# Chunk-by-chunk stage heads, an earlier token load, squares summed on VectorE and a last half in quarters, in an encoder block on eight cores

**Trace summary.** How to read it: one execution, slowest core, us unless ns; L and a number is a source line. 1 busy time by engine, 2 the same in 40 slices (tenths; PEclk the granted TensorE clock), 3 DMA queues, 4 the chain that set the end, 5 groups by cost and what they waited for, 6 DMA issues and landing times.

```text
span 1556.2 us, 20021 instructions; the slowest of 8 cores (1549.1 to 1556.2 us)
## 1 busy us (share of the span) xinstructions
PE 1499.5 (96%) x7312; PEld 661.8 (43%) x7312; DVE 508.2 (33%) x824; ACT 452.6 (29%) x671; POOL 66.5 (4%) x129
## 2 busy tenths in 40 slices
PE   5799999999999999999999999999999999999996
PEld 2244444444443344444444444444433344444442
DVE  2221222311266565311223312112466455211113
ACT  2312211211337733312222311111356534111111
POOL 0000000000000000000000000000000000000000
PEclk9899999999999999999999999999999999999998
DMA  9573244998842343643264993244421433433323
GB/s 169 162 129 57 52 75 84 183 179 141 131 71 42 55 75 61 136 81 54 50 129 76 188 211 62 52 75 88 79 55 29 78 69 72 82 68 58 66 39 108
DMA packets 31391, 142.85 MB, mean 92 GB/s; under 512 B 2752, under 2 KB 3136, under 8 KB 20800
## 3 DMA queue, kind: packets, MB, share of 16 engines
q0 software_dynamic: 18000, 115.09, 42.8%
q1 hardware_dynamic: 13296, 26.48, 5.3%
HBM read 248.25 MB, written 8.39 MB: 165 GB/s over the span
## 4 chain that ended last, share of the span: by engine, by line
PE 90%; DMA 3%; DVE 3%; ACT 2%; issue 2%; DVEq 0%; POOL 0%; SPq 0%; ACTq 0%; POOLq 0%
PE ps L382 82%; PE ps L788 3%; PE ps L702 2%; DMA xs<-xT 2%; PE ps L398 2%; PE ps L750 1%; DMA ring<-wst 1%; DVE hs L412 1%; DVE xs L412 1%; DVE areg L803 1%; ACT ftmp L762 0%; ACT L406 0%; DVE areg L412 0%; ACT Pt L762 0%; ACT areg L674 0%
## 5 line engine op out<-in xcount | busy, mean ns | idle before, releaser
L382 PE MATMUL ps<-hs,ring 128*128 128x512 bf16 x3808 | 839.3, 381 | 15.3 <-DVE hs L412 13.1
L382 PEld LDWEIGHTS ps<-hs,ring 128*128 128x128 bf16 x3808 | 373.7, 98 | 469.4 <-issue 24.9
L382 PE MATMUL ps<-areg,ring 128*128 128x512 bf16 x2144 | 486.8, 379 | 4.7 <-ACT areg L674 2.9
L382 PEld LDWEIGHTS ps<-areg,ring 128*128 128x128 bf16 x2144 | 209.7, 98 | 258.9 <-issue 10.5
L479 DVE TENSOR_TENSOR areg<-ftmp,ps 128x512 bf16<-128x512 f32 x198 | 135.8, 687 | 539.8 <-PE ps L382 502.8
L477 ACT ACTIVATE ftmp<-ps 128x512 f32<-128x512 f32 x198 | 118.2, 597 | 514.9 <-PE ps L382 513.9
L394 ACT ACTIVATE sqt<-xs 128x512 bf16<-128x512 f32 x120 | 74.5, 628 | 365.0 <-DVE xs L489 304.7
L489 DVE SCALAR_TENSOR_TENSOR xs<-ps,xs 128x512 f32<-128x512 f32 x72 | 49.6, 690 | 254.8 <-PE ps L382 254.8
L316 POOL DMA_DIRECT2D ring<-wst x125 | 66.3, 531 | 1427.0 <-PE ps L382 1114.5
L398 PE MATMUL ps<-sqt,ones_bf 128*128 128x512 bf16 x144 | 53.9, 392 | 20.1 <-ACT sqt L394 19.9
L412 DVE SCALAR_TENSOR_TENSOR hs<-xs,cvt,rtmp 128x512 bf16<-128x512 f32 x80 | 54.4, 745 | 45.7 <-ACT rtmp L408 45.7
(11 more groups left out here) (56 smaller groups left out, 457.5 us busy)
## 6 DMA issues: line engine op xcount, KB each, us to landing
ring<-wst POOLq DMA_DIRECT2D x81, 1024.0 KB, 9.8
ring<-wst POOLq DMA_DIRECT2D x40, 704.0 KB, 7.5
outT<-xs SPq DMA_DIRECT2D x16, 512.0 KB, 12.6
xs<-xT SPq DMA_DIRECT2D x3, 2048.0 KB, 24.1
areg<-xT SPq DMA_DIRECT2D x3, 1536.0 KB, 12.8
xs<-xT SPq DMA_DIRECT2D x8, 512.0 KB, 13.7
ring<-wst POOLq DMA_DIRECT2D x2, 512.0 KB, 9.9
biasT<-bt SPq DMA_DIRECT2D x1, 1024.0 KB, 8.9
```

The costliest lines, as they stand in the source:

```text
L382: ins = t.matmul(out_ap, l, r, start=(i == 0), stop=(i == n - 1))
```

**Timings so far.**

| | before |
|---|---|
| Time, median of 3 runs | 1558.64 us (1558.02 to 1559.19) |
| Time of the profiled execution | 1557.7 us |
| Its span, slowest core (all cores 1549.1 to 1556.2) | 1556.2 us |
| TensorE matmuls busy | 1499.5 us (96%) |
| VectorE busy | 508.2 us (33%) |
| ScalarE busy | 452.6 us (29%) |
| Ones matmuls (L398) | 144, 53.9 us busy |
| TensorE behind squares (L398 <- ACT sqt) | 19.9 us, 9 times |
| Moved by the DMA queues | 142.85 MB |

**Reference program.**

```python
def rmsnorm(x, g):
    xf = x.astype(jnp.float32)
    y = xf * lax.rsqrt(jnp.mean(xf * xf, axis=-1, keepdims=True) + EPS)
    return (y * g.astype(jnp.float32)).astype(x.dtype)

def swiglu(x, w_gate, w_up, w_down):
    return (jax.nn.silu(x @ w_gate) * (x @ w_up)) @ w_down
...
        x = x + 0.5 * swiglu(rmsnorm(x, ffn1_norm[l]), ffn1_w_gate[l], ffn1_w_up[l], ffn1_w_down[l])
        h = rmsnorm(x, mix_norm[l])
        u = h @ w_in[l]                                                  # (B, S, IN_WIDTH)
...
        y_pool = pool_mixer(u_pool, pool_w[l], pool_scale[l]) @ w_branch_pool[l]     # (B, S, D)
        y_attn = chunk_attention(q, k, v, rel_bias[l]) @ w_branch_attn[l]           # (B, S, D)
        gates = jax.nn.sigmoid(h @ w_gate[l] + b_gate[l]).reshape(b, s, N_BRANCHES, d)
        merged = gates[:, :, 0] * y_pool + gates[:, :, 1] * y_attn
        x = x + merged @ w_out[l]
        x = x + 0.5 * swiglu(rmsnorm(x, ffn2_norm[l]), ffn2_w_gate[l], ffn2_w_up[l], ffn2_w_down[l])
    return rmsnorm(x, final_norm)
```

**Modification.** Six things change. The first matmul group of a gate-and-up stage, of two parts of the input projection and of a down projection is issued in pieces (`mm_stepped`), each waiting for its own chunks. The second half's first tokens are loaded after slot 0. In 11 norms the squares of chunks 0 to 5 are added in float32 on VectorE, split into a bfloat16 part and its remainder, and summed by two ones matmuls, with chunks 6 and 7 as before; the other 7 norms keep eight. In the attention two pieces of the gate matmuls are put ahead of the first scores, the pooling maps use banks 6 and 7 alone, and the bank rotation begins again at 0 behind it. In the last super-tile's last half, the last three output chunks, the norm and the store go in two parts of 256 tokens, after the queued work has been put out. One delay of a queued ones matmul goes from 2 to 1.

```diff
         def load_first_a1():
             for kp in range(4):
                 P.op("sp", dma_fn(xs[:, 2 * kp:2 * kp + 2, 512:1024], xTv[:, 2 * kp:2 * kp + 2, 1024:1536]),
-                     reads=[B_ring[1]], writes=[B_x[2 * kp][1], B_x[2 * kp + 1][1]], dma=f"xa{kp}")
+                     reads=[B_ring[0]], writes=[B_x[2 * kp][1], B_x[2 * kp + 1][1]], dma=f"xa{kp}")
...
+        def mm_stepped(out_ap, pairs, common, each, bank, cuts):
+            n = len(pairs)
+            cuts = [0] + list(cuts) + [n]
+            for lo, hi in zip(cuts[:-1], cuts[1:]):
+                def fn(t, lo=lo, hi=hi):
+                    ins = None
+                    for i in range(lo, hi):
+                        l, r = pairs[i]
+                        ins = t.matmul(out_ap, l, r, start=(i == 0), stop=(i == n - 1))
+                    return ins
+                P.op("pe", fn, reads=common + each[lo:hi], writes=[B_bank[bank]])
...
+        sq_free = [None] * NSQ
+
+        def take_sq():
+            qi = nxt("sq", NSQ)
+            while any(it[1] is sq_free[qi] for it in late):
                 late.pop(0)[1]()
-            qi = nxt("sq", NSQ)
+            return qi
+
+        def put_late(qi, n, fn):
+            sq_free[qi] = fn
+            late.append((n, fn))
...
+        def norm_sum(src, sbuf, kc, b, lag, acc, st, done=None):
+            aap, abuf = acc
+            if kc == 0:
+                P.op("act", (lambda e: e.activation(out=aap, in_=src, func=AF.Square)), reads=[sbuf], writes=[abuf])
+                return
+            qi = take_sq()
+            P.op("act", (lambda e: e.activation(out=sqt[:, qi, :], in_=src, func=AF.Square)),
+                 reads=[sbuf], writes=[B_sq[qi]])
+
+            def once(key, fn):
+                def run():
+                    if key not in st:
+                        st[key] = True
+                        fn()
+                return run
+
+            def ones(rhs, rbuf, start, stop):
+                P.op("pe", (lambda t: t.matmul(bank_ap(b), ones_bf[:], rhs, start=start, stop=stop)),
+                     reads=[rbuf, B_ones], writes=[B_bank[b]])
+
+            def add():
+                P.op("dve", (lambda e: e.tensor_tensor(out=aap, in0=aap, in1=sqt[:, qi, :], op=ALU.add)),
+                     reads=[B_sq[qi]], writes=[abuf])
+
+            if kc < 5:
+                put_late(qi, 2, add)
+            elif kc == 5:
+                low = aap[:, 0:256].bitcast(BF16)
+
+                def split():
+                    add()
+                    P.op("dve", (lambda e: e.tensor_copy(out=sqt[:, qi, :], in_=aap)),
+                         reads=[abuf], writes=[B_sq[qi]])
+                    P.op("dve", (lambda e: e.tensor_tensor(out=low, in0=aap, in1=sqt[:, qi, :], op=ALU.subtract)),
+                         reads=[B_sq[qi]], writes=[abuf])
+
+                def both():
+                    st["split"]()
+                    ones(sqt[:, qi, :], B_sq[qi], True, False)
+                    ones(low, abuf, False, False)
+                st["split"] = once("splitdone", split)
+                st["both"] = once("bothdone", both)
+                late.append((2, st["split"]))
+                put_late(qi, 4, st["both"])
+            else:
+                def last():
+                    st["both"]()
+                    if kc == 7:
+                        st["six"]()
+                    ones(sqt[:, qi, :], B_sq[qi], False, kc == 7)
+                    if kc == 7:
+                        done()
+                if kc == 6:
+                    st["six"] = once("sixdone", last)
+                    put_late(qi, lag + 1, st["six"])
+                else:
+                    put_late(qi, lag + 1, last)
...
-        def fed_norm(s, lags, then):
+        def fed_norm(s, lags, then, summed=True, quarters=False):
+            st = {}
+
             def feed(m):
                 def done():
                     norm_stat(NB[s], s)
                     then(s)
-                norm_square(xs_ap(m, s), B_x[m][s], m, NB[s], lags[m == 7], done if m == 7 else None)
+                if summed:
+                    norm_sum(xs_ap(m, s), B_x[m][s], m, NB[s], lags[m == 7], (ftmp[:, 3 + s, :], B_tmp[3 + s]), st,
+                             done if m == 7 else None)
+                else:
+                    norm_square(xs_ap(m, s), B_x[m][s], m, NB[s], lags[m == 7], done if m == 7 else None, quarters)
...
+        def far_norm(get, bufs, r, then=None, acc=None, summed=True):
             th = []
+            st = {}
+            acc = acc or (rtmp[:, r * 512:(r + 1) * 512], B_rtmp[r])
...
-                    mm_group(bank_ap(bb),
-                             [(ring[:, sl, base + kc * 128: base + (kc + 1) * 128], hs[:, kc, cols])
-                              for kc in range(8)], hreads, bb)
+                    pairs = [(ring[:, sl, base + kc * 128: base + (kc + 1) * 128], hs[:, kc, cols]) for kc in range(8)]
+                    if jp == 0 and jj == 0 and which == 0:
+                        mm_stepped(bank_ap(bb), pairs, [wbuf], [B_h[kc][s] for kc in range(8)], bb, (1, 2, 4, 6))
+                    else:
+                        mm_group(bank_ap(bb), pairs, hreads, bb)
...
+            if m == 0:
+                mm_stepped(bank_ap(b), pairs, [B_ring[sl]], [B_a[j][s] for j in range(NJ)], b, (NJ - 3, NJ - 1))
+                tick()
+            else:
+                mm_group(bank_ap(b), pairs, [B_a[j][s] for j in range(NJ)] + [B_ring[sl]], b, parts=2)
...
+        def end_quarter(q, slots, own0):
+            t0 = 512 + q * 256
+            pc = NB[1 + q] * 512
+            for m, sl in slots:
+                b = nxt("bank", NBANK)
+                mm_group(bank_ap(b, 256), [(ring[:, sl, j * 128:(j + 1) * 128], a_ap(j, 1)[:, q * 256:(q + 1) * 256])
+                                           for j in range(NJ)],
+                         [B_a[j][1] for j in range(NJ)] + [B_ring[sl]], b)
+                P.op("dve", (lambda e, m=m, b=b: e.scalar_tensor_tensor(
+                    out=xs[:, m, t0:t0 + 256], in0=bank_ap(b, 256), scalar=0.5, in1=xs[:, m, t0:t0 + 256],
+                    op0=ALU.mult, op1=ALU.add)), reads=[B_bank[b]], writes=[B_xq[m][q]])
+                qi = take_sq()
+                P.op("act", (lambda e, m=m, qi=qi: e.activation(out=sqt[:, qi, 0:256], in_=xs[:, m, t0:t0 + 256],
+                                                                func=AF.Square)),
+                     reads=[B_xq[m][q]], writes=[B_sq[qi]])
+
+                def ones_mm(m=m, qi=qi):
+                    P.op("pe", (lambda t: t.matmul(ps[:, pc:pc + 256], ones_bf[:], sqt[:, qi, 0:256], start=False,
+                                                   stop=(m == 7))),
+                         reads=[B_sq[qi], B_ones], writes=[B_bank[NB[1 + q]]])
+                    if m == 7:
+                        finish()
+
+                def finish():
+                    ra = rtmp[:, t0:t0 + 256]
+                    P.op("act", lambda e: e.activation(out=ra, in_=ps[:, pc:pc + 256], func=AF.Ln, scale=1.0 / D,
+                                                       bias=epst[:, 0:1]),
+                         reads=[B_bank[NB[1 + q]], B_g32], writes=[B_rq[q]])
+                    P.op("act", lambda e: e.activation(out=ra, in_=ra, func=AF.Exp, scale=-0.5),
+                         reads=[B_rq[q]], writes=[B_rq[q]])
+                    for kc in range(8):
+                        P.op("dve", (lambda e, kc=kc: e.scalar_tensor_tensor(
+                            out=xs[:, kc, t0:t0 + 256], in0=xs[:, kc, t0:t0 + 256],
+                            scalar=cvt[:, C_GF + kc:C_GF + kc + 1], in1=ra, op0=ALU.mult, op1=ALU.mult)),
+                            reads=[B_rq[q], B_const], writes=[B_xq[kc][q]])
+                        if kc % 2:
+                            P.op("sp", dma_fn(outv[:, kc - 1:kc + 1, own0 + t0:own0 + t0 + 256],
+                                              xs[:, kc - 1:kc + 1, t0:t0 + 256]),
+                                 reads=[B_xq[kc - 1][q], B_xq[kc][q]], dma=f"st{own0}_q{q}_{kc}")
+                put_late(qi, 2, ones_mm)
+                tick()
...
+                if s == 1 and end is not None:
+                    while late:
+                        tick()
+                    for m in range(8):
+                        for q in range(2):
+                            B_xq[m][q].w = B_x[m][1].w
+                            B_xq[m][q].r = list(B_x[m][1].r)
+                    handoff([B_rtmp[1]], B_rq)
+                    for q in range(2):
+                        end_quarter(q, last, end)
+                    continue
...
+            if c == 0 and cq in (0, 2):
+                mm_stepped(bank_ap(b), pairs, [B_ring[sl]], each, b, (1, 2, 4, 6))
+            else:
+                mm_group(bank_ap(b), pairs, each + [B_ring[sl]], b)
...
+                if not i:
+                    d(2)
                 issue_S(i)
                 tick()
                 if i:
```

(89 more changed lines are left out.)

**Predicted.** TensorE, busy 1499.5 of 1556.2 us, was taken as the bound; savings of 9.5 (ones matmuls), 10 (start), 1 (heads), 3.5 (attention) and 2 (end) sum to 26 us, giving 1533 us, range 1526 to 1542.

**After the run.** The edit saved 0.84% of the run time.

The changed kernel takes 1545.64 us (median of 4 runs, 1545.05 to 1545.97), 13.1 us less than the kernel before in the same session (1558.76 us, median of 4 runs); the ratio to the kernel before is 0.9916, with an interval of 0.9899 to 0.9933. The forecast was 1533 us, 26 us less, so about half of it came.

What follows compares the result with a forecast made beforehand.

Steps and rivals of the forecast that it cites:

- the start: First stage: second half's tokens issued some 8 us sooner remove two TensorE stalls; 10 us, not the 13 of the gaps.
- the attention: Attention: moving the pooling products off banks 0 and 1 takes 3 to 4 of 5.1 us behind their copies; 3.5 summed.
- Fewer ones matmuls: Eleven of 18 norms sum squares on VectorE: 44 fewer ones matmuls at 0.216 us each, 9.5 us saved.
- the stage heads outside the start: Chunk-by-chunk waiting at matmul groups behind the norm's products, outside the heads already counted: 1 us saved.
- The end: Last half, 256 tokens at a time: some 4 us less after the last products, drain about 2 us, net 2 us.
- The feared price of 256-column matmuls: In the slower case (1570 us, chance of slower 0.02): 132 matmuls of 256 columns cost as much as 512, 14 us more.

**Why the prediction was wrong.**

The direction was right and the size was twice too large: 13.1 us came of a forecast 26. The main cause of what came is the smaller number of ones matmuls, some 7 us of it: with eight of them in every norm again the gain shrinks by 7.3 us. The shortfall lies in two of the five terms of the forecast, the start and the attention.

**The start, 10 us forecast, 1.0 us on the slowest core, 0.4 us on the mean of the eight.** The prediction took it that the second half's tokens, asked for earlier, come earlier and end two stalls of TensorE, and it set aside 3 us for the weight slots that share the DMA engines. That was the step that failed. On core 6, the slowest, the load was issued 5.6 us earlier (8 us had been reckoned with), but only its first quarter came earlier. TensorE's waits between 40 and 75 us were 2.45, 3.15 and 4.97 us before, 10.6 in all, where the prediction counted gaps of 13; after, they were 7.71 us in one piece and 2.7 us in five small ones, 10.4 in all. The DMA engines are full at the start, and so it is bound by what is asked of them, not by when. The view of the DMA queues over the first 90 us of the changed kernel has, in tenths for 40 slices of 2.25 us, their mean busy share:

```profile
DMA  0799888999999999999899999998000000000996
```

From 4.5 to 63 us they are 80% busy or more, and mostly over 90%. From 32 to 48 us the queues moved (packets, MB written, share of the engines' time):

```profile
q0 software_dynamic: 318, 2.33, 86.3%
q1 hardware_dynamic: 320, 0.62, 14.2%
```

The weights are in the first line, the tokens in the second. Both queues get the same number of packets, but a weight packet holds 7.3 KB as written (twice that as read) and a token packet 1.9 KB. So while weights were queued, the tokens got a seventh of the engines' time. The Trainium skill, "DMA: Bandwidth & Descriptors", section "Queues, rings and completion order", says that each engine "round-robins between the queue rows it has work for, at *packet* granularity"; the 318 and 320 packets agree with that.

Three runs settle it. With the load put back behind the second weight slot the kernel took 1544.66 us, the same within the intervals. With the last two of the first five weight slots held until the tokens had landed, the tokens came by 39.7 us, but TensorE then waited 7.22 us for weights, and the kernel took 1545.3 us, the same again. Only with three of those slots left out (their products taken from other weights) did TensorE start the second half at 57 us instead of 69, and the kernel took 1536.33 us, 9 us less than the kernels that load everything. So the 10 us that the prediction counted do lie in these gaps, but bytes hold them there; no order of the loads that was tried gave them back on the slowest core. About a third of them is TensorE's clock: on core 6 the granted clock from 40 to 60 us is 0.83 in the changed kernel, after the long wait, and 1.00 in the kernel with less to load, 3.4 us of full clock. Whether the DMA engines themselves or the memory behind them set the pace, no run here separates.

**The attention, 3.5 us gained forecast, 2.2 us lost.** The prediction priced the waits behind the pooling maps' copies and left the two gate pieces that go ahead of the first scores out of its sum. The waits that it priced fell by 1.1 of 5.1 us only. The new banks removed one wait of the second attention,

```profile
1221.71 2.84 PE L382 MATMUL ps<-hs,ring 128*128 128x512 bf16 x8 [2.27 <-ACT areg L674]
```

but the maps now wait once more in each attention, 0.56 us, and the other four waits, 2.9 us together, stayed. The gate pieces shift every later gate piece by one, and with it VectorE's copy of a finished gate bank. VectorE in the changed kernel, in one cycle of five units (start us, us):

```profile
510.60 0.69 DVE L870 COPY areg<-ps 128x512 f32<-128x512 f32 x1
511.21 0.69 DVE L921 TENSOR_TENSOR ps<-ps,biasT 128x512 f32<-128x512 f32 x1
511.81 0.68 DVE L966 TENSOR_TENSOR areg<-ps,rtmp 128x512 bf16<-128x512 f32 x1
```

and in the kernel before:

```profile
516.29 0.70 DVE L758 TENSOR_TENSOR ps<-ps,biasT 128x512 f32<-128x512 f32 x1 [0.42 <-PE ps L750]
516.90 0.68 DVE L803 TENSOR_TENSOR areg<-ps,rtmp 128x512 bf16<-128x512 f32 x1
517.50 0.68 DVE L707 COPY areg<-ps 128x512 f32<-128x512 f32 x1
```

The copy now stands ahead of the bias add and the division, and the product with the values, which waits for the division, starts late:

```profile
512.74 0.62 PE L951 MATMUL ps<-ftmp,Vt 128*64 128x512 bf16 x4 [0.52 <-DVE areg L966]
```

Before, that wait was 0.26 us:

```profile
517.84 0.62 PE L788 MATMUL ps<-ftmp,Vt 128*64 128x512 bf16 x4 [0.26 <-DVE areg L803]
```

The cycle went from 8.71 to 8.97 us, and over the 12 such waits of two attentions the total went from 3.5 to 6.4 us. With the first piece put back the kernel took 1540.39 us, 4 to 5 us less than kernels that have it moved, and the total fell to 3.3 us. These 3.1 us are the order of VectorE's work; the rest goes with TensorE's clock, which with the piece moved fell at the end of the second attention by up to 3.4 us of full clock, and with it back at the end of the first by 1.7 us. VectorE was busy for 36% of the span; here its order mattered, not its load.

**What held, and one term that was luckier than reasoned.** Fewer ones matmuls are the main cause of the measured gain. The forecast was 44 at 0.216 us, 9.5 us; undoing the sums cost about 7.3 us. In the trace TensorE waits 1.2 us for VectorE's sums and splits; the rest of the difference is within the intervals of the two ratios. The sums and the stage heads outside the start gave 10.6 us together on the slowest core, where 9.5 and 1 were forecast. That near agreement of the two together is luck: with the sums undone 3.1 us of it remain, so the heads (with the shorter delay of a ones matmul) gave three times their forecast, and the sums less than theirs. The end gave 2.4 us on that core in the trace, 2 being forecast, but with the last half in one piece again the kernel took 1545.64 us, so the times don't show it. The feared price of 256-column matmuls did not come: 0.113 us each, about half of a large one.

**What to carry to other kernels.**

Before a load is moved forward, look at the DMA engines in that stretch: here they were already full, an earlier issue only changed which buffer was late, and only fewer bytes helped. In a loop in which engines hand work to each other in a fixed order, moving one item shifts all that follow; follow the order of work on each engine that touches it, also of one that is mostly idle. A saving of matmuls on a TensorE that is 96% busy can be priced from the distance between groups; here that gave 9.5 us, and about 7.3 us came.

**What the runs showed of the hardware.**

TensorE's clock can fall for a few microseconds behind a gap at the end of an attention, and not on every core. On core 6 of the changed kernel the two stretches from 1205 to 1215 us read (stretch, us, PE busy, PEld, DVE, ACT, POOL, granted clock, DMA share, GB/s):

```profile
1205.00:1210.00 5.00, 3.00 (x22) 1.08 (x23) 1.34 (x5) 4.25 (x6) 0.00 (x0) 0.88 0.67 118
1210.00:1215.00 5.00, 5.00 (x24) 1.73 (x23) 0.61 (x1) 3.88 (x7) 0.53 (x1) 0.50 0.46 95
```

and on core 0:

```profile
1205.00:1210.00 5.00, 3.00 (x28) 1.22 (x24) 0.96 (x5) 4.83 (x7) 0.00 (x0) 1.00 0.76 134
1210.00:1215.00 5.00, 4.95 (x28) 2.20 (x28) 0.69 (x1) 4.69 (x8) 0.53 (x1) 1.00 0.52 100
```

Both cores were busy for 3.00 of the first 5 us, but core 6 then ran at 0.50, which is 1.2 of 2.4 GHz, and core 0 at full speed. So the same program at the same place loses a few microseconds on some cores of an execution. Here the two cores that lost most, 2 and 6, are the two slowest (1544.3 and 1544.4 us).

A wait can cost more than its length: behind the wait of 7.71 us at the start, TensorE ran from 51.50 to 55.00 us at a granted clock of 0.50, and 16 matmuls took 5.33 us, where the next 16 took 3.62 us.
